# A feed-forward down product as seven block products instead of eight

### What does this kernel compute?

```python
D_MODEL, SEQ, D_FF = 1024, 1024, 2816

def _wkv7(r, decay, k, v, kk, a):        # chunks of 64 tokens, one after the other
    def step(S, inp):
        r_t, w_t, k_t, v_t, kk_t, a_t = inp
        sa = jnp.einsum('bhvk,bhk->bhv', S, -kk_t)
        S = (S * w_t[:, :, None, :] + sa[..., None] * (kk_t * a_t)[:, :, None, :]
             + v_t[..., None] * k_t[:, :, None, :])
        return S, jnp.einsum('bhvk,bhk->bhv', S, r_t)
...

def _channel_mixer(hn, w_up, ffn_conv_w, ffn_conv_b, w_down):
    f = jnp.einsum('btd,df->btf', hn, w_up)
    f = _causal_dwconv(f, ffn_conv_w) + ffn_conv_b
    gate, up = jnp.split(f, 2, axis=-1)
    return jnp.einsum('btf,fd->btd', jax.nn.gelu(gate) * up, w_down)

h = h + _rms_norm(_token_mixer(_rms_norm(h, pre_mix_g), ...), post_mix_g)
h = h + _rms_norm(_channel_mixer(_rms_norm(h, pre_ffn_g), ...), post_ffn_g)
# then second_block: its projections w_in_2, two attentions, a feed-forward, a gate, on h
```

### What was edited?

The 22 x 8 blocks of `w_down` and the 22 x 2 blocks of f are taken as 2 x 2 quarters (11 tiles of f each, four output tiles each, 512 tokens each). Seven products of sums of quarters replace the eight of quarters; in each, 11 steps of 12 matmuls. The sums of weights (`s1` to `s4`) are made by GpSimd in the recurrence, from quarters loaded into buffers that are free there, and stored in DRAM, from where the down product loads them like its other weights, 39 units in place of 44. The sums of f are made by VectorE within the down product, from 33 + 11 + 11 further half tiles of f; low parts are now made for 77 operands in place of 44. The seven results are added up by VectorE in the output tiles (32 reads of product banks in place of 16). The reload of h, the squares of the norm and the high parts of `u3` move to later units; the banks of what follows are renamed (`late`), with no change of its work.

```diff
-SUMS_BEHIND_DOWN = ((25, 0, range(4)), (28, 0, range(4, 8)), (37, 1, range(4)))
+SUMS_BEHIND_DOWN = ((28, 0, range(4, 8)), (30, 0, range(4)), (36, 1, range(4)))
+KD = NF1 // 2
+T_LOADS = {5 + i: (i,) for i in range(KD)}
+T4_LOADS = {16: (0, 1), 17: (2, 3), 18: (4, 5), 19: (6, 7), 20: (8, 9), 21: (10,)}
+T1_LOADS = {22: (0,), 24: (1, 2), 25: (3, 4), 26: (5, 6), 27: (7,), 28: (8, 9), 29: (10,)}
+U3_BEHIND = (28, 29, 30, 31, 30, 31, 32, 33)
...
+            def sums_step(i):                      # SyncE
+                sp.wait_ge(*l_ws.at(i, "s4"))
+                for dst, src in ((s13_scr, w11_w21), (s2_scr, w22), (s4_scr, w12)):
+                    sp.dma_start(dst[i], src[:].rearrange("p k m -> p (k m)")).then_inc(sums_out, 16)
+                if i + 1 < KD:
+                    sp.wait_ge(sums_out, SUMS_OUT + 48 * (i + 1))
+                    quarters_load(i + 1)
...
                 if k == 3:                         # behind_load, between the loads of weights
                     behind_z(1)
                     bet_reload(1)
+                    sums_step(0)
                     behind_z(2)
                     kap_reload(1)
+                    sums_step(1)
...
+            def down_sums(i):                      # GpSimd
+                def step(name, dst, one, other, op):
+                    nc.gpsimd.tensor_tensor(dst, one, other, op).then_inc(*l_ws.inc(name))
+                w11, w21 = w11_w21[:, 0:4, :], w11_w21[:, 4:8, :]
+                pool.wait_ge(quarters_in, QUARTERS_IN + 48 * (i + 1))
+                step("s3", w21, w11, w21, ALU.subtract)
+                pool.wait_ge(*l_ws.at(i, "s3"))
+                step("s2", w22[:], w22[:], w21, ALU.subtract)
+                pool.wait_ge(*l_ws.at(i, "s2"))
+                step("s1", w11, w22[:], w11, ALU.add)
+                step("s4", w12[:], w12[:], w22[:], ALU.subtract)
...
                 split(n)
+                for i in {4: (5,)}.get(n - U_OUT1, ()):
+                    down_sums(i)
...
+                for i in {1: (0,), 2: (1, 2), 3: (3, 4), 4: (6,), 5: (7, 8), 6: (9, 10)}.get(n - U_OUT1, ()):
+                    down_sums(i)
...
-            def down_unit(u):
+            def down_step(s):                      # TensorE
-                q, i = u // DOWNS, u % DOWNS
-                n = U_D + u
+                r, i = divmod(s, KD)
+                n = U_D + s // 2
                 hi, lo = weights_at(n)
-                pe.wait_ge(w_ready, n + 1)
-                if q % 2 == 0:
-                    pe.wait_ge(*d_fl.at(NF1 * (q // 2) + 2 * i + 1, "lo"))
+                if s % 2 == 0:
+                    pe.wait_ge(w_ready, n + 1)
+                pe.wait_ge(*d_fl.at(place_of(r, i), "lo"))
+                f_hi, f_lo, _ = operand(r, i)
                 for m in range(4):
...
-                    for t in range(2):
-                        f_hi, f_lo, _ = f_slot(2 * i + t)
-                        for r, (w, x) in enumerate(((hi, f_hi), (hi, f_lo), (lo, f_hi))):
-                            ins = mm(down_bank(q, m), w[:, 4 * t + m, :], x, start=i + t + r == 0, stop=i == DOWNS - 1 and t == 1 and r == 2)
+                    for q, (w, x) in enumerate(((hi, f_hi), (hi, f_lo), (lo, f_hi))):
+                        ins = mm(down_bank(r, m), w[:, 4 * (s % 2) + m, :], x, start=i + q == 0, stop=i == KD - 1 and q == 2)
...
+            def t_sums(i):                         # VectorE
+                b22, b12, b11 = t2_cells(i)[1][1], t3_cells(i)[1][1], z_cell(i)[1]
+                for q in range(2):
+                    dve.wait_ge(*f_landed(2 * KD + 3 * i + q))
+                V.tensor_tensor(b12, b22, b12, ALU.subtract).then_inc(*d_t.inc("sum"))
+                dve.wait_ge(*f_landed(2 * KD + 3 * i + 2))
+                dve.wait_ge(*d_t.at(2 * i, "sum"))
+                V.tensor_tensor(b11, b12, b11, ALU.add).then_inc(*d_t.inc("sum"))
...
+            for i in range(KD):
+                t_sums(i)
+                if i:
+                    t_lows(i - 1)
+                if i in (2, 8):
+                    last_sums(i // 8)
...
+            def middle():
+                for i in range(8, KD):
+                    f_low(6, i)
+                last_sums(5)
```

More of the change, by code:

```diff
@@ L132 @@
 UNITS_OUT1 = 4 * KT // 2
-UNITS_FFN1 = 2 * NF1 + 2 * NF1
+DOWN_STEPS = 7 * KD
+DOWN_UNITS = -(-DOWN_STEPS // 2)
+UNITS_FFN1 = 2 * NF1 + DOWN_UNITS
 UNITS_IN2 = 11
@@ new lines, in cell, with h_cell, z_cell, t2_cells @@
+        def cell(j, q):
+            return cells(j)[q]
+        def h_cell(e):
+            c = slice(HT, T) if e % 2 else slice(0, HT)
+            return h_r[:, e // 2, c], h[:, e // 2, c]
+        def z_cell(i):
+            if i < 4:
+                return z_cells[:, i, :], z_whole[:, i, :]
+            return cell(8 + (i - 4) // 2, i % 2) if i < 10 else cell(11, 0)
+        def t2_cells(i):
+            return (h_cell(4 * i), h_cell(4 * i + 1)) if i < 4 else [cell(i - 4 if i < 8 else 2 * i - 4, q) for q in range(2)]
@@ new lines, in t3_cells, with t4_cells, t1_high, b22_cells @@
+        def t3_cells(i):
+            return (h_cell(4 * i + 2), h_cell(4 * i + 3)) if i < 4 else [cell(i if i < 8 else 2 * i - 3, q) for q in range(2)]
+        def t4_cells(i):
+            return [cell(18 + i, q) for q in range(2)] if i < 4 else t2_cells(i)
+        def t1_high(i):
+            return cell(4 + i // 2, i % 2) if i < 8 else cell(20 + (i - 8) // 2, i % 2)
+        def b22_cells(i):
+            high_ = cell(21, 1) if i == 0 else cell((i - 1) // 2, (i - 1) % 2) if i < 9 else cell(12, i - 9)
+            low_ = cell(11, 1) if i == 0 else cell(13 + 2 * ((i - 1) // 2), (i - 1) % 2) if i < 7 else cell(18 + (i - 7) // 2, (i - 7) % 2)
+            return high_, low_
@@ new lines, in place_of, with operand @@
+        def place_of(r, i):
+            return KD * r + i if r < 2 else 2 * KD + 2 * i + r - 2 if r < 4 else KD * r + i
+        def operand(r, i):
+            if r < 2:
+                high_, low_ = (cell(KD * r + i, q) for q in range(2))
+            elif r < 5:
+                high_, low_ = (t2_cells, t3_cells, t4_cells)[r - 2](i)
+            else:
+                high_, low_ = (t1_high(i), z_cell(i)) if r == 5 else b22_cells(i)
+            return high_[0], low_[0], (z_cell(i) if r == 2 else low_)[1]
@@ L590, in half_of, with f_landed, behind_step, down_done @@
             return slice(64 * hh, 64 * hh + 64)
-        def f_landed(b, j, more=1):
-            n = NF1 * b + j
-            return f_in[n % 4], F_IN + 16 * (n // 4 + more)
+        def f_landed(k):
+            return f_in[k % 4], F_IN + 16 * (k // 4 + 1)
+        def behind_step(s):
+            return w_used, used(U_D + s // 2) + 1
+        def down_done(r, m):
+            if m == 3 and (r % 2 or r == 6):
+                return behind_step(KD * r + KD - 1)
+            return dn1, (0, 4, 7, 11, 14, 18, 21)[r] + m + 1
+        def complete(b, m):
+            return d_f_last.at((((16, 4), (20, 28))[b][m // 4]) + m % 4, "add")
         def st_slot_free(i):
@@ L631, in load @@
             def load(n, s):
[L633 to L645, removed]
+                if U_D <= n < U_IN2:
+                    for q in range(loads_of(n)):
+                        r, i = divmod(2 * (n - U_D) + q, KD)
+                        first_, second_ = weights[STORED_DOWN + 2 * i], weights[STORED_DOWN + 2 * i + 1]
+                        src = (first_[:, 0:HT], second_[:, HT:], s2_scr[i], s13_scr[i][:, HT:], second_[:, 0:HT], s13_scr[i][:, 0:HT], s4_scr[i])[r]
+                        sp.dma_start(w_raw[s][:, 4 * q:4 * q + 4, :].rearrange("p k m -> p (k m)"), src).then_inc(w_landed[s], 16)
+                    return
@@ new lines, in f_load, with b1_load @@
+            def f_load(k, dst, tile_, half):
+                if k > 3:
+                    sp.wait_ge(*f_landed(k - 4))
+                sp.dma_start(dst, f_scr[tile_][:, HALVES[half]]).then_inc(f_in[k % 4], 16)
+            def b1_load(j):
+                sp.wait_ge(f_out, F_OUT + 16 * (j + 1))
+                sp.wait_ge(*((w_used, U_ST), st_used.at(NST - 1, "m1"), st_used.at(NST - 1, "m2"), st_used.at(NST - 1, "m3"),
+                             st_used.at(NST - 1, "m7"), st_used.at(NST - 1, "m7"))[j // 4])
+                f_load(j, cell(j, 1)[1], j, 0)
@@ new lines, in t_load @@
+            def t_load(i):
+                if i == 0:
+                    sp.wait_ge(*st_used.at(NST - 1, "m4"))
+                    sp.wait_ge(h_out, H_OUT)
+                    sp.wait_ge(*d_s.at(NST - 1, "prod"))
+                if i >= 4:
+                    sp.wait_ge(*behind_step(T_BEHIND[i]))
+                for q, (dst, tile_, half) in enumerate(((t2_cells(i)[1], KD + i, 1), (t3_cells(i)[1], i, 1), (z_cell(i), i, 0))):
+                    f_load(2 * KD + 3 * i + q, dst[1], tile_, half)
@@ L867, in split @@
                 hi, lo = weights_at(n)
+                part = slice(0, 4 * loads_of(n)) if U_D <= n < U_IN2 else slice(0, 8)
```

(106 more changed lines are left out.)

294 lines of the change are left out of this document (176 added, 118 removed).

### What does the profiler show before the change?

How to read it: one execution, slowest core, us unless ns; L and a number is a source line. 1 busy time by engine, 2 the same in 40 slices (tenths; PEclk the granted TensorE clock), 3 DMA queues, 4 the chain that set the end, 5 groups by cost and what they waited for, 6 DMA issues and landing times.

```text
span 1657.7 us, 25267 instructions; the slowest of 8 cores (1648.6 to 1657.7 us)
## 1 busy us (share of the span) xinstructions
PE 1606.3 (97%) x10460; PEld 1244.3 (75%) x10460; DVE 999.0 (60%) x1182; ACT 653.5 (39%) x925; POOL 660.2 (40%) x359
## 2 busy tenths in 40 slices
PE   7999999989899999899999999999999999999997
PEld 5777788877776767688888888888777678565775
DVE  5577789832256789776676777723453434323887
ACT  5333411142344465443334433423423430053776
POOL 1434341222322305877777876444444164000000
PEclk9999999999999999999999999999999999999999
DMA  6133353345426541222222232756322121783994
GB/s 194 42 104 97 96 159 102 101 149 143 137 83 188 175 153 44 96 77 77 76 77 90 77 126 68 232 187 194 124 90 89 39 68 61 237 270 133 325 327 145
DMA packets 93217, 217.61 MB, mean 131 GB/s; under 512 B 28200, under 2 KB 34728, under 8 KB 93104
## 3 DMA queue, kind: packets, MB, share of 16 engines
q1 hardware_dynamic: 60304, 176.77, 33.9%
q10 hardware_dynamic: 32800, 39.23, 7.0%
HBM read 180.81 MB, written 35.13 MB: 130 GB/s over the span
## 4 chain that ended last, share of the span: by engine, by line
PE 87%; DVE 7%; issue 2%; ACT 2%; DMA 1%; POOL 1%; SPq 0%; ACTq 0%; DVEq 0%; POOLq 0%
PE ps L1311 21%; PE ps L908 16%; PE ps L1331 14%; PE ps L1389 4%; PE ps L1604 4%; PE ps L1122 3%; PE ps L1466 3%; PE ps L1255 3%; PE ps L1025 3%; PE ps L1268 2%; PE ps L1058 1%; PE ps L965 1%; PE ps L1413 1%; PE ps L1480 1%; DVE own_lo L1707 1%
## 5 line engine op out<-in xcount | busy, mean ns | idle before, releaser
L878 POOL TENSOR_TENSOR w_lo<-w_raw,w_hi 128x1024 fp32r<-128x1024 f32 x99 | 254.5, 2571 | 322.3 <-ACT w_hi L2605 319.7
L824 POOL TENSOR_TENSOR w_hi<-w_raw,cst 128x1024 fp32r<-128x1024 f32 x33 | 85.5, 2592 | 275.1 <-PE ps L908 143.3
L2605 ACT ACTIVATE w_hi<-w_raw 128x1024 fp32r<-128x1024 f32 x66 | 69.8, 1059 | 260.4 <-PE ps L1331 165.8
L908 PE MATMUL ps<-u_hi,w_hi 128*128 128x512 f32 x432 | 138.6, 402 | 12.3 <-DVE w_lo L1707 11.5
L908 PE MATMUL ps<-u_lo,w_hi 128*128 128x512 f32 x432 | 134.2, 392 | 0.0
L908 PE MATMUL ps<-u_hi,w_lo 128*128 128x512 f32 x432 | 133.8, 391 | 0.0
L908 PEld LDWEIGHTS ps<-u_hi,w_hi 128*128 128x128 f32 x432 | 80.8, 189 | 36.4 <-DVE w_lo L1707 11.5
L1331 PE MATMUL ps<-u_hi,w_hi 128*128 128x512 f32 x256 | 100.8, 394 | 0.0
L1331 PE MATMUL ps<-u_lo,w_hi 128*128 128x512 f32 x256 | 99.6, 389 | 0.0
L1331 PE MATMUL ps<-u_hi,w_lo 128*128 128x512 f32 x256 | 99.6, 389 | 0.0
L908 PEld LDWEIGHTS ps<-u_lo,w_hi 128*128 128x128 f32 x432 | 81.7, 189 | 17.5
(11 more groups left out here) (430 smaller groups left out, 4140.8 us busy)
## 6 DMA issues: line engine op xcount, KB each, us to landing
w_raw<-weights SPq DMA_DIRECT2D x142, 512.0 KB, 3.7
ring<-own_weights SPq DMA_DIRECT2D x114, 512.0 KB, 12.4
f_scr<-sq ACTq DMA_DIRECT2D x22, 512.0 KB, 2.8
u_whole<-f_scr SPq DMA_DIRECT2D x32, 256.0 KB, 4.3
x<-xT SPq DMA_DIRECT2D x8, 512.0 KB, 13.1
o_scr<-o_st ACTq DMA_DIRECT2D x16, 256.0 KB, 4.3
o<-o_scr SPq DMA_DIRECT2D x4, 1024.0 KB, 9.8
h<-xT SPq DMA_DIRECT2D x16, 256.0 KB, 5.8
```

The costliest lines, as they stand in the source:

```text
L824: return nc.gpsimd.tensor_tensor(dst, src, ones, ALU.mult)
L878: nc.gpsimd.tensor_tensor(lo[:], w_raw[s][:], hi[:].bitcast(F32), ALU.subtract).then_inc(w_ready, 1)
L908: ins = mm(acc[:, c], w[s][:, k, :], x[:, c], start=start and j == 0, stop=stop and j == 2)
L2605: A(weights_at(n)[0][:], w_raw[raw_slot(n)][:], ACT.Copy).then_inc(*a_wh.inc("hi"))
```

### What were the times without the change?

| what | before |
|---|---|
| median of 3 runs (lowest, highest) | 1662.47 us (1660.47, 1663.97) |
| the profiled execution: its time; span of its slowest core | 1659.52 us; 1657.7 us |
| TensorE busy, of the span | 1606.3 us (97%) |
| VectorE, ScalarE, GpSimd busy | 999.0, 653.5, 660.2 us |
| granted TensorE clock, cores | 0.992 to 0.996 |
| 1050 to 1100 us: busy us of PE, DVE, ACT, POOL | 50.00, 24.52, 20.06, 21.60 |
| 1100 to 1150 us | 50.00, 12.86, 13.70, 22.53 |
| 1150 to 1200 us | 50.00, 25.75, 19.92, 21.05 |
| 1200 to 1250 us | 50.00, 21.92, 14.06, 21.28 |

### What was predicted before the run?

TensorE, never resting in the down product, was taken to bound it by its matmul count. Fewer matmuls -30 us, VectorE waits +4 us and recurrence +5 us gave -21 us, 1641.5 us; range 1629 to 1656 us.

### Did it help?

New time over old: 1.0165, so slower.

| | before | after |
|---|---|---|
| median | 1661.34 us | 1688.03 us |
| ratio, 95% interval | | 1.0165 [1.0148, 1.0183] |
| span of the profiled core, granted clock | 1657.7 us, 0.994 | 1683.4 us, 0.983 |
| HBM read, written | 180.81, 35.13 MB | 198.11, 46.66 MB |
| down product, first to last matmul start | 1044 to 1294 us | 1097 to 1319 us |

The kernel became 1.65% slower, some 27 us.

The account below looks back on a forecast made before the run.

Parts of the forecast that it names:

- What the seven products bring: Down product: 924 matmuls instead of 1056, 132 fewer at 0.227 us each, 30.0 us less if the operands keep up.
- waits where VectorE has to keep up: Down product: VectorE's added low parts, sums and product reads fit on average; short waits at half starts and hand-over, 4 us.
- VectorE standing still beside GpSimd in the recurrence: Recurrence: one in six GpSimd sums holds VectorE's state chain about 1 us, 7 us, partly showing on TensorE: 5 us.
- the price of placing the weight sums in the recurrence: Recurrence: 44 GpSimd operations of about 1.2 us, 53 us, fit its room; only VectorE's hold-up costs, 5 us.
- The strongest way to the other side: Middle products paced by VectorE and GpSimd, 31 us, and recurrence losing 12 us: about 1675 us; chance of slower 0.07.
- the pacing of the products: Middle products: VectorE and GpSimd, holding each other up, make each of 44 steps 3.4 us instead of 2.7, 31 us.

### Why was the prediction wrong?

The forecast was 1641.5 us, faster by 21; the kernel took 1.0165 [1.0148, 1.0183] of before, slower by 27 us.

- **What the seven products bring: right.** The forecast took 132 matmuls less at 0.227 us, 30 us, minus 4 us of waits where VectorE has to keep up. The trace shows the down product at 222 us instead of 250, with 0.8 us of waits inside it for GpSimd's low parts and 0.5 us for VectorE, and a kernel with nothing of the new work in the recurrence (copies of the same bytes made later, during the up product) took 0.9837 [0.9820, 0.9853] of before, 28 us less.
- **VectorE standing still beside GpSimd in the recurrence: small, as forecast.** The forecast gave 5 us for it. With the 44 sums alone, made on quarters loaded once, the median span of the undisturbed cores grew by 4 us against a kernel with none, and the up product began at 649.5 us instead of 647.5 on core 1: 2 to 4 us. That the two engines hold each other up was seen before the change, where two low parts took 3.17 us beside a split instead of 1.36 us. The Trainium skill, in Advanced Engine Details and Errata, section GPSIMD Details, says that GpSimd shares a read and a write interface with VectorE, and that this conflicts with VectorE's instructions that have two SBUF inputs. The trace agrees: each of the two low parts is a subtraction with two such inputs.
- **The step that failed: the price of placing the weight sums in the recurrence, 5 us, which counted GpSimd's sums and VectorE's standing still beside them, and put the transfers and the waits that bind them at nothing.** The placing cost 50 to 55 us: the up product, behind the recurrence, starts at 701.7 us instead of 646.6 on core 1, and at 701.0 instead of 650.5 by the median of the eight cores. It came in two parts of similar size.
- **First part, the bytes, about 25 us.** Eleven steps read and write some 23 MB more between 364 and 555 us. With copies of these bytes from DRAM to DRAM alone, nobody waiting for them and no sums, the up product started 24 us later on core 1 than with neither, the span of the undisturbed cores grew by 25 us, and the kernel stood at 1.0020 [0.9966, 1.0075], its gain gone. With the real loads and stores and their waits, but no sums, it grew by 21 us. With the same copies during the up product the kernel stood at 0.9837 of before and nothing was lost. The forecast looked at the recurrence's windows for GpSimd's room (14 us in 50) and not at the DMA share of 0.43 to 0.56 in the same lines.
- **Second part, the chain of steps, about 25 us** (on core 1 the up product starts at 701.7 us against 677.4 us with the sums and copies of the bytes and no waits; by the span of the undisturbed cores 27 us). Neither the sums without waits nor the waits without sums cost this: it is the whole loop of load, sums, store and the next load into the same buffers, some 18 us, eleven times. Up to two of them stand between two units of the filling weights, which followed each other by about 20 us before and now do so by about 35 us. All that is issued behind them in either SyncE's or GpSimd's order comes late. Moving the steps bears this out in part: with one step behind each unit, and every sum, byte and wait kept, the units came by some 22 us and the long stops in the recurrence went, but the last steps then fell behind the recurrence and held TensorE there for 21 us, so the kernel got back some 10 us of the 25 that the change had lost, and took 1.011 of before. Three reloads that came late are not the cause by themselves: with these issued by ScalarE the kernel still took 1.0171 of before. Nor is SyncE's order alone: with the steps' transfers in GpSimd's own queue it took 1.024 of before.
- **The strongest way to the other side** was seen in VectorE and GpSimd pacing the products, and 12 us lost in the recurrence. The loss in the recurrence was the right place with a quarter of the size, and VectorE's hold-up the wrong reason; the pacing of the products did not happen.

So the main cause of the slower kernel is the placing of eleven serial load, sum and store steps in the recurrence: they cost 50 to 55 us there, about half through their bytes and half through their chain of waits, against 28 us won in the down product.

What stays open is why the bytes cost time. With the copies alone TensorE idled 19.9 us in the recurrence waiting for nothing that the profile names, instead of 6.4 us, and some of these stops cut a run of equal matmuls in two. The instruction queue of the DMA engines moved 1.34 MB in 82 packets in the changed kernel, 16 KB each (83 packets in the kernel before), over the same 16 engines as the copies; that late instructions are what TensorE stood for fits this, and was not tested. The Trainium skill, in Advanced Engine Details and Errata, section ISA Cache, gives an instruction cache line as 16 KB, 256 instructions. The packet size in the trace agrees with the line. It stays open, too, what made the copies free during the up product: the matmuls are larger there, but the DMA engines were also less busy (before the change, on core 1, a share of 0.22 to 0.29 from 600 to 750 us, where it was 0.48 to 0.53 from 350 to 450 us).

### What carries over to other kernels?

Work moved onto an idle engine is priced by its whole loop, load, work, store and the wait that frees the buffer, times its count, against the time between the things that stand behind it in every in-order queue that it touches; the engine's busy share says nothing of that. Look at the DMA share in the rows where the new bytes will run, and, if the work has no fixed place, try it where TensorE runs large matmuls and the DMA engines have room: here copies of the same 23 MB were free there and cost 24 us beside small dependent ones. The whole loop with its sums and waits was not timed in that place. When one late transfer is found to stall an engine, free it and time the kernel before calling it the cause: here the waits for three such transfers vanished and not one microsecond came back.

### What did the runs show of the hardware that was not expected?

- Transfers that no engine waits for slowed TensorE in a stretch of small matmuls (over 1000 in 50 us): its unnamed idle time went from 6.4 us without them to 19.9 us with them, while in a stretch of some 218 large ones in 50 us the same transfers cost nothing.
- The clock adds to a stall: in the windows of 50 us shown of the changed kernel and of the copies alone, with TensorE busy 41 to 44 us the granted clock was 0.86 to 0.97, and with 31 to 34 us it was 0.83, a mix of the full 2.4 GHz and the lower 1.2 GHz, where it had been 0.97 to 1.00 at 45 to 50 us.
- Moving the steps' loads and stores from SyncE's to GpSimd's queue made the kernel slower, 1.024 instead of 1.0165 of before (undisturbed cores: 40 us above before instead of 25), with the same engine making the same sums.
